# Pooling windows moved from VectorE adds to TensorE matmuls, and the input loaded tile by tile, in a hybrid decoder trunk

## The chip, the cores and the metric

The kernel runs on all 8 cores of one Trainium2 chip. Each core works on two of the 16 sequences and shares nothing with the others but the memory. The time is the device time in microseconds of the slowest core, for one launch. The profile is one execution, taken on the slowest core (core 6), where nothing else is said.

## What is computed

Input x is (16, 2048, 1024) in float32. The trunk has a pooling layer with a feed-forward block, then an attention layer with a second feed-forward block, then a last RMSNorm. The part that the change touches is the first layer's token mixer:

```python
def multiscale_pool(h, w_pool, scale):
    cs = jnp.concatenate([jnp.zeros((B, 1, D), jnp.float32), jnp.cumsum(hf, axis=1)], axis=1)
    for g, w in enumerate(POOL_WINDOWS):        # (2, 4, 8, 16), 256 channels each
        lo = jnp.maximum(t + 1 - w, 0)
        cnt = jnp.minimum(t + 1, w)
        mean = (cs[:, 1:, sl] - cs[:, lo, sl]) / cnt
        diffs.append(mean - hf[:, :, sl])
    y = jnp.einsum('bsgc,gce->bsge', d, w_pool)
    return y * scale

x = x + multiscale_pool(rmsnorm(x, norm_g[0, 0]), pool_w[0], pool_scale[0])
x = x + conv_ffn(rmsnorm(x, norm_g[0, 1]), ...)     # then attention, the second FFN, the last norm
```

Each channel takes the mean over its last 2, 4, 8 or 16 positions minus the token itself, and a 256x256 matrix per group mixes the result. The first w-1 positions of a sequence divide by their own count.

## The kernel before

**Layout.** A core keeps one whole sequence in SBUF, transposed: `xT`, 8 chunks of 128 channels by 2048 positions, float32. All stages work on it in place. Everything else lives in one arena whose buffers are laid over one another stage by stage: the pooling buffers, the feed-forward buffers (`hT` in the first 16 KB of a partition, `actb` in the next 44 KB, then work buffers and weights), the attention buffers, and the output buffer `ost` (8 chunks of 512 positions, 16 KB from the arena's start, one copy).

**Order of the work.** The program is written out in Python, one instruction after the other. A small scheduler (`Sched`) puts each on its engine's queue in the order of the calls and adds a semaphore wait wherever byte ranges overlap. So each engine runs in strict program order, and aliased buffers in the arena make waits too. For each of the two sequences `s`, `_main` does:

1. Load: 8 DMAs of 1 MB each on SyncE's queue (group `xin`), one per channel chunk. Their completion value is set to the last one's, so whoever needs any of xT waits for all 8 MB. Then POOL's queue gets the load of the pooling matrices (`pwb`), which has a cast from float32 to bfloat16, as every weight load has. Behind it stand the first `wup` loads of the feed-forward block.
2. Pooling, four tiles of 512 positions (`ti`). `norm_rstd` squares the eight chunks on ACT (into `sq`), adds them up over channels with eight matmuls against a matrix of ones, and makes 1/rms with a Ln and an Exp on ACT. DVE then writes the normed tile with eight scalar_tensor_tensor (`stt`) into `hb` (528 columns: 16 of the tile before, copied by ACT, and 512 new). DVE makes the window sums by doubling: 1, 2, 3 and 4 adds for the windows 2, 4, 8 and 16, each over two chunks, and one `stt` per group that scales, subtracts and writes `dT` in bfloat16. PE multiplies `dT` by the pooling matrices (16 matmuls), and DVE adds each of the 8 results into xT. The banks 2 to 7 of PSUM rotate.
3. `ffn(0)`: two halves of 1024 positions; 22 chunks of up-projection with a convolution on ACT and DVE and a gate, then the down-projection.
4. Keys, values, queries and attention, tile by tile, then `ffn(1)`.
5. Last norm, four tiles: `norm_rstd`, eight `stt` into `ost[0]`, and eight output DMAs of 256 KB on SyncE's queue. Since `ost` has one copy, a tile's `stt` wait for the output DMAs of the tile before. After the fourth tile the next sequence's load is issued, which needs xT free.

The helper lines in the profile are L372 (`mm`), L377 and L379 (`act`), L383 (`stt`), L387 (`tt`), L395 (`cp` on ACT), L176 (every DMA). Names of tiles: "arena" is any buffer of the arena, "sqs" the squares, "lnb" and "rstd" the norm's, "csts" the constant matrices.

## Time and profile before

| what | value |
|---|---|
| runs shown | 4250.79 and 4491.87 us, median 4371.33 us |
| profiled execution, its own time | 4250.78 us |
| its span on core 6, from first to last instruction | 4249.1 us |
| spans of the 8 cores | 4231.8 to 4249.1 us |
| mean granted TensorE clock | 0.913 to 0.919 of full |
| PE busy | 3432.8 us, 81% |
| DVE, ACT, POOL busy | 46%, 52%, 16% |
| HBM read, written, per core | 430.49 MB, 16.78 MB |

The span and the execution's own time lie 1.7 us apart, so what is saved in the span is saved in the time. The busy shares are means over stages that have different limits: the feed-forward blocks and attention keep PE busy, while the start, the pooling stages and the passage from the first sequence to the second do not. The profile gives a chain of waits (what released what, back from the last instruction), a timeline of each engine, tables of stretches with the granted clock, and the packets of each DMA queue. Queue q0 (software_dynamic) carries what POOL issues, q1 (hardware_dynamic) what SyncE issues.

### The profile page before, as it was taken

What the parts mean: (1) busy time and instruction counts of PE and PEld (TensorE: products, weight loads), DVE (VectorE), ACT (ScalarE), POOL (GpSimd) and SP (SyncE); (2) the same over time, 40 slices, a digit from 0 to 9 for tenths busy, and PEclk for the clock granted to TensorE, in tenths of its full rate; (3) what the DMA queues carried; (4) which work ended last, traced back from release to release, by engine and by line L of the source; (5) the groups of instructions that cost most, each with busy time, mean ns of one, the idle gap of its engine ahead of it and who ended that gap; (6) DMA issues with size and microseconds to landing.
All of it is one profiled execution on the core that took longest, in us unless ns stands there. A gap on an engine that the chain in (4) does not pass through costs nothing.

```text
span 4249.1 us, 51237 instructions; the slowest of 8 cores (4231.8 to 4249.1 us)
## 1 busy us (share of the span) xinstructions
PE 3432.8 (81%) x15702; PEld 1441.1 (34%) x16000; DVE 1941.5 (46%) x2252; ACT 2195.0 (52%) x3944; POOL 663.7 (16%) x647
## 2 busy tenths in 40 slices
PE   1499998677787889999814999986777879799997
PEld 0144444232333224444301444442323233244443
DVE  4873653433314126547258727434332241274563
ACT  1262761637392885448212618516464929753581
POOL 0042230010101003314100413210000010032230
PEclk9699999889898999999857999998989989999998
DMA  4044434231304004344530443351313040143434
GB/s 113 5 75 68 68 63 74 35 65 16 65 1 72 8 6 83 62 77 74 111 118 8 77 79 60 60 82 27 59 23 58 1 80 1 25 73 66 74 64 120
DMA packets 79317, 243.92 MB, mean 57 GB/s; under 512 B 8912, under 2 KB 9040, under 8 KB 77008
## 3 DMA queue, kind: packets, MB, share of 16 engines
q0 software_dynamic: 67248, 206.70, 29.2%
q1 hardware_dynamic: 11808, 33.93, 2.4%
q8 instruction: 140, 2.29, 0.2%
q14 instruction: 121, 0.99, 0.1%
HBM read 430.49 MB, written 16.78 MB: 105 GB/s over the span
## 4 chain that ended last, share of the span: by engine, by line
PE 68%; ACT 11%; DVE 9%; issue 5%; DMA 5%; POOL 1%; SPq 0%; ACTq 0%; DVEq 0%; POOLq 0%
PE PS L372 68%; ACT arena L377 5%; DVE arena L383 5%; DVE arena L387 3%; ACT arena L379 2%; ACT sqs L379 2%; DMA xTs<-xT 2%; DMA arena<-wv 1%; DMA arena<-wo 1%; DVE arena L396 1%; POOL arena L387 1%; ACT lnb L377 1%; ACT rstd L379 1%; DVE kq L666 0%; DMA outT<-arena 0%
## 5 line engine op out<-in xcount | busy, mean ns | idle before, releaser
L372 PE MATMUL PS<-arena 128*128 128x512 bf16 (+6 forms) x13425 | 3113.9, 379 | 477.5 <-DVE arena L383 246.5
L372 PEld LDWEIGHTS PS<-arena 128*128 128x128 bf16 (+1 forms) x13696 | 1293.9, 99 | 2256.0 <-issue 1114.8
L383 DVE SCALAR_TENSOR_TENSOR arena<-PS,vecs,arena 128x1022 f32<-128x1022 f32 x704 | 901.9, 1281 | 329.2 <-ACT arena L377 266.0
L377 ACT ACTIVATE arena<-PS,kq 128x512 bf16<-128x512 f32 (+3 forms) x1280 | 718.5, 633 | 70.8 <-PE PS L372 58.6
L377 ACT ACTIVATE arena<-PS,vecs 128x1024 f32<-128x1024 f32 x352 | 421.9, 1199 | 304.9 <-PE PS L372 304.6
L387 POOL TENSOR_TENSOR arena<-arena 128x1024 bf16<-128x1024 f32 x176 | 413.6, 2351 | 727.4 <-ACT arena L379 727.4
L372 PE MATMUL PS<-arena,csts 128*128 128x512 bf16 (+3 forms) x1278 | 447.3, 355 | 49.6 <-ACT arena L379 43.7
L387 DVE TENSOR_TENSOR xTs<-xTs,PS 128x512 f32<-128x512 f32 x192 | 132.0, 688 | 655.4 <-PE PS L372 655.4
L372 PE MATMUL PS<-sqs,csts 128*128 128x512 bf16 x487 | 171.0, 424 | 272.7 <-ACT sqs L379 266.1
L396 DVE COPY arena<-PS 128x512 f32<-128x512 f32 x128 | 82.5, 686 | 650.2 <-PE PS L372 650.2
L383 DVE SCALAR_TENSOR_TENSOR arena<-xTs,vec,rstd 128x512 bf16<-128x512 f32 (+1 forms) x384 | 258.0, 746 | 181.0 <-ACT rstd L379 158.7
L379 ACT ACTIVATE sqs<-arena 128x512 bf16<-128x512 bf16 x192 | 122.8, 640 | 393.3 <-PE PS L372 209.6
L377 ACT ACT_TABLE_LOAD x8 | 10.3, 1283 | 598.2 <-PE PS L372 598.2
L379 ACT ACTIVATE arena<-arena 128x512 f32<-128x512 f32 (+1 forms) x368 | 298.7, 834 | 19.0 <-DVE arena L383 10.4
L176 POOL DMA_DIRECT2D arena<-wo x64 | 33.8, 528 | 1218.1 <-PE PS L372 1208.7
L387 DVE TENSOR_TENSOR arena<-arena 128x512 f32<-128x512 f32 (+4 forms) x216 | 183.4, 876 | 87.6 <-ACT arena L379 80.6
L379 ACT ACTIVATE sqs<-xTs 128x512 bf16<-128x512 f32 x320 | 170.1, 613 | 88.2 <-DMA xTs<-xT 88.2
L377 ACT ACTIVATE arena<-uh,arena,vecs 128x1 f32<-128x1 f32 x528 | 185.1, 382 | 34.5 <-ACT arena L377 2.2
L176 POOL DMA_DIRECT2D arena<-wup x176 | 101.2, 579 | 629.9 <-PE PS L372 624.6
L377 ACT ACTIVATE lnb<-PS,vec 128x512 f32<-128x512 f32 x40 | 27.5, 687 | 330.5 <-PE PS L372 330.4
L372 PEld LDWEIGHTS PS<-sqs,csts 128*128 128x128 bf16 x512 | 50.5, 99 | 412.2 <-issue 388.6
L396 DVE CAST arena<-PS 128x512 bf16<-128x512 f32 (+1 forms) x192 | 114.4, 596 | 130.1 <-PE PS L372 129.4
(41 smaller groups left out, 962.9 us busy)
## 6 DMA issues: line engine op xcount, KB each, us to landing
arena<-wup POOLq DMA_DIRECT2D x176, 512.0 KB, 5.1
arena<-wdn POOLq DMA_DIRECT2D x64, 704.0 KB, 7.3
xTs<-xT SPq DMA_DIRECT2D x16, 1024.0 KB, 19.2
arena<-wk POOLq DMA_DIRECT2D x64, 256.0 KB, 4.3
arena<-wv POOLq DMA_DIRECT2D x32, 512.0 KB, 7.0
arena<-wq POOLq DMA_DIRECT2D x64, 256.0 KB, 5.1
arena<-wo POOLq DMA_DIRECT2D x64, 256.0 KB, 4.2
outT<-arena SPq DMA_DIRECT2D x64, 256.0 KB, 2.8
```

The source lines that it names most:

```text
L176: return e.dma_start(out=out_ap, in_=in_ap)
L372: S.op("pe", lambda e: e.matmul(out.ap, lhsT=lhsT.ap, rhs=rhs.ap, start=start, stop=stop), reads=[lhsT, rhs], writes=[out])
L377: f = lambda e: e.activation(out=out.ap, in_=in_.ap, func=func, bias=apof(bias), scale=apof(scale))
L379: f = lambda e: e.activation(out=out.ap, in_=in_.ap, func=func, bias=bias, scale=scale)
L383: return S.op(eng, lambda e: e.scalar_tensor_tensor(out=out.ap, in0=in0.ap, scalar=apof(scalar), in1=in1.ap, op0=op0, op1=op1), reads=[in0 ...
L387: return S.op(eng, lambda e: e.tensor_tensor(out=out.ap, in0=in0.ap, in1=in1.ap, op=op), reads=[in0, in1], writes=[out])
L396: return S.op(eng, lambda e: e.tensor_copy(out=out.ap, in_=in_.ap), reads=[in_], writes=[out])
```

## The change

Four things are edited.

1. **Window sums on PE.** `hb` becomes bfloat16. For each chunk `cc` of a group with window w, PE runs w matmuls of 128x128 by 128x512 that accumulate in one PSUM bank: the stationary matrix is the identity times 1/w - 1 for shift 0, and times 1/w for the others; the moving operand is `hb` read from column 16 - j on. That makes 2 x (2+4+8+16) = 60 matmuls per tile. ACT casts each of the 8 banks into `dT`. The wide DVE adds and the scaling `stt` are gone. The constants grow from 3 to 11 matrices.
2. **The first positions.** For tile 0 alone, DVE computes the first 16 positions in float32 on narrow buffers (`hfx`, `tA`, `tB`) and overwrites the first w-1 columns of `dT`.
3. **The load of x** is cut by tile of 512 positions: 32 DMAs of 256 KB (rows of 2 KB) in four groups `xin0` to `xin3`, and a tile waits only for its own group. For the second sequence, the 8 loads of a tile are issued right behind the 8 output DMAs of the same tile in the last norm of the first sequence.
4. **Places in the arena.** The pooling buffers are smaller, so `pwb` moves from byte 67072 to byte 34816 of a partition, which is where chunks 9 and 10 of `actb` lie. `l01` now shares `lnb`, and an unused buffer is dropped.

```diff
--- before.py
+++ after.py
@@ -281,7 +281,7 @@
-    cst_d = dt_in("cst", [128, 3, 128])
+    cst_d = dt_in("cst", [128, 11, 128])
...
-        cst = S.sbuf("csts", [3, 128], BF16)
+        cst = S.sbuf("csts", [11, 128], BF16)
...
-        ARENA_BYTES = 124 * 1024
+        ARENA_BYTES = 123 * 1024
@@ -326,11 +326,10 @@
-        hb = [bp.take("hb%d" % i, [8, 528], F32) for i in range(2)]
-        tA = bp.take("tA", [2, 528], F32)
-        tB = bp.take("tB", [2, 528], F32)
-        tC = bp.take("tC", [2, 528], F32)
-        tD = bp.take("tD", [2, 528], F32)
+        hb = [bp.take("hb%d" % i, [8, 528], BF16) for i in range(2)]
+        hfx = bp.take("hfx", [8, 32], F32)
+        tA = bp.take("tA", [2, 32], F32)
+        tB = bp.take("tB", [2, 32], F32)
         dT = [bp.take("dT%d" % i, [8, 512], BF16) for i in range(2)]
         pwb = bp.take("pwb", [4, 2, 256], BF16)
...
@@ -478,14 +472,22 @@
+        def load_x(s_, tiles=(0, 1, 2, 3)):
+            for ti_ in tiles:
+                xl = [S.dma("sp", xT.v(c, slice(512 * ti_, 512 * ti_ + 512)).ap, xT_d[s_, c, :, 512 * ti_:512 * ti_ + 512], "xin%d" % ti_,
+                            writes=[xT.v(c, slice(512 * ti_, 512 * ti_ + 512))]) for c in range(8)]
+                for o in xl:
+                    o.val = xl[-1].val
+
         def _main():
           for s in range(NSEQ):
-              xl = [S.dma("sp", xT.v(c).ap, xT_d[s, c], "xin", writes=[xT.v(c)]) for c in range(8)]
-              for o in xl:
-                  o.val = xl[-1].val
+              if s == 0:
+                  load_x(0)
...
@@ -499,29 +501,30 @@
-                  for g, w in ((3, 16), (0, 2), (2, 8), (1, 4)):
...
-                      if ti == 0:
+                  for gi, w in enumerate((2, 4, 8, 16)):
+                      for cc in (2 * gi, 2 * gi + 1):
+                          pd = gps(512, banks=(2, 3, 4, 5, 6, 7))
+                          for j in range(w):
+                              mm(pd, cst.v(3 + 2 * gi + (1 if j else 0)), hbc.v(cc, slice(16 - j, 528 - j)), j == 0, j == w - 1)
+                          cp(dTc.v(cc), pd, eng="act")
+                  if ti == 0:
+                      memset(hfx.v(slice(0, 8), slice(0, 16)), 0.0)
+                      for c in range(8):
+                          stt(hfx.v(c, slice(16, 32)), xT.v(c, slice(0, 16)), g32(C_NG + c), rb.v(slice(0, 16)), ALU.mult, ALU.mult)
+                      for g, w in enumerate((2, 4, 8, 16)):
...
@@ -803,6 +806,8 @@
                   out_dmas.extend(od)
+                  if s + 1 < NSEQ:
+                      load_x(s + 1, (ti,))
...
@@ -844,7 +849,10 @@
-    cst = np.zeros((128, 3, 128), np.float32)
+    cst = np.zeros((128, 11, 128), np.float32)
+    for gi, w in enumerate((2, 4, 8, 16)):
+        cst[:, 3 + 2 * gi, :] = np.eye(128, dtype=np.float32) * (1.0 / w - 1.0)
+        cst[:, 4 + 2 * gi, :] = np.eye(128, dtype=np.float32) * (1.0 / w)
```

What is cut out there: the old loop of adds, whose body is in the listing above, and the same adds on 32 columns that fill the new `ti == 0` block.

On ACT, from the Exp of tile 0 to the norm of tile 1. Before (names: "arena<-arena 128x8x16" is the copy of the 16 carried columns):

```order
L379 ACTIVATE sqs<-xTs 128x512 x8
L377 ACTIVATE lnb<-PS,vec 128x512 [waits s_pe,s_act]
L379 ACTIVATE rstd<-lnb 128x512 [waits s_act]
L395 COPY arena<-arena 128x8x16 [waits s_dve]
L379 ACTIVATE sqs<-xTs 128x512 x8
```

After, from the Exp of tile 0 on:

```order
L373 ACTIVATE rstd<-lnb 128x512 [waits s_act]
L389 CAST arena<-PS 128x512 [waits s_pe] x8
L389 COPY arena<-arena 128x8x16 [waits s_dve]
L373 ACTIVATE sqs<-xTs 128x512 [waits d_xin1]
L373 ACTIVATE sqs<-xTs 128x512 x7
L371 ACTIVATE lnb<-PS,vec 128x512 [waits s_pe,s_act]
L373 ACTIVATE rstd<-lnb 128x512 [waits s_act]
```

Eight casts out of PSUM now stand ahead of the next tile's squares, which before came right after the Exp and the copy.

On SyncE's queue, the load of the first sequence to the outputs of the second. Before:

```order
L176 DMA xTs<-xT 128x2048 x8
L176 DMA outT<-arena 128x512 [waits s_dve] x32
L176 DMA xTs<-xT 128x2048 [waits d_xin,s_act]
L176 DMA xTs<-xT 128x2048 [waits s_act] x7
L176 DMA outT<-arena 128x512 [waits s_dve] x32
```

After, up to the third tile's load for the second sequence:

```order
L176 DMA xTs<-xT 128x512 x32
L176 DMA outT<-arena 128x512 [waits s_dve] x8
L176 DMA xTs<-xT 128x512 [waits s_act] x8
L176 DMA outT<-arena 128x512 [waits s_dve] x8
L176 DMA xTs<-xT 128x512 [waits s_act] x8
L176 DMA outT<-arena 128x512 [waits s_dve] x8
L176 DMA xTs<-xT 128x512 [waits s_act] x8
```

The 8 loads of a tile now stand between the outputs of one tile and those of the next.

On POOL's queue, the end of the first sequence's second feed-forward block: the last two `wdn` loads, the pooling matrices and the first `wup` loads for the second sequence. Before:

```order
L176 DMA arena<-wdn 128x2816 [waits d_wdn0,s_pe]
L176 DMA arena<-wdn 128x2816 [waits d_wdn1,s_pe]
L176 DMA arena<-pw 128x2048 [waits s_pool]
L176 DMA arena<-wup 128x2048 [waits d_wup0]
L176 DMA arena<-wup 128x2048 [waits d_wup1]
L176 DMA arena<-wup 128x2048 [waits d_wup2]
```

After:

```order
L176 DMA arena<-wdn 128x2816 [waits d_wdn0,s_pe]
L176 DMA arena<-wdn 128x2816 [waits d_wdn1,s_pe]
L176 DMA arena<-pw 128x2048 [waits s_pool,s_pe]
L176 DMA arena<-wup 128x2048 [waits d_wup0]
L176 DMA arena<-wup 128x2048 [waits d_wup1]
L176 DMA arena<-wup 128x2048 [waits d_wup2]
```

The load of the pooling matrices has a wait on PE besides that on POOL, and the five `wup` loads stand behind it in the queue.

## Rows read from the trace of the kernel before

**Rows 1.** The page: shares of the chain that ended last, by engine.
```profile
PE 68%; ACT 11%; DVE 9%; issue 5%; DMA 5%; POOL 1%; SPq 0%; ACTq 0%; DVEq 0%; POOLq 0%
```

**Rows 2.** Chain of waits, 0 to 450 us: start us, us, what.
```profile
7.48 44.23 DMA xTs<-xT
...
58.45 5.40 DVE arena L383 x8
...
205.30 10.74 PE PS L372 x49
```

**Rows 3.** Timeline of DVE, 100 to 205: start us, us, instruction, [idle before].
```profile
124.63 5.39 DVE L383 SCALAR_TENSOR_TENSOR arena<-xTs,vec,rstd 128x512 f32<-128x512 f32 x8 [2.15 <-ACT rstd L379]
...
148.20 5.78 DVE L383 SCALAR_TENSOR_TENSOR xTs<-PS,vecs,xTs 128x512 f32<-128x512 f32 x8
155.84 5.39 DVE L383 SCALAR_TENSOR_TENSOR arena<-xTs,vec,rstd 128x512 f32<-128x512 f32 x8 [1.86 <-ACT rstd L379]
...
188.50 5.39 DVE L383 SCALAR_TENSOR_TENSOR arena<-xTs,vec,rstd 128x512 bf16<-128x512 f32 x8 [2.72 <-ACT rstd L379]
```

**Rows 4.** Timelines of PE and ACT in the pooling stages.
```profile
121.08 1.89 PE L372 MATMUL PS<-sqs,csts 128*128 128x512 bf16 x7
...
2230.91 5.28 PE L372 MATMUL PS<-arena 128*128 128x512 bf16 x12 [7.17 <-DVE arena L383]
...
130.31 4.26 ACT L379 ACTIVATE sqs<-xTs 128x512 bf16<-128x512 f32 x8
```

**Rows 5.** ACT's groups by form: shapes xcount | busy us, mean ns | idle.
```profile
L379 ACT ACTIVATE arena<-PS 128x512 f32<-128x512 f32 x128 | 69.4, 601 | 2.0 <-PE PS L372 2.0
...
L395 ACT COPY arena<-arena 128x128 f32<-128x128 f32 x6 | 1.8, 298 | 33.5 <-DVE arena L383 33.5
```

**Rows 6.** Stretches where the first FFN begins; last columns: PEclk, DMA share, GB/s.
```profile
194.00:196.00 2.00, 0.20 (x1) 0.14 (x2) 1.20 (x2) 0.63 (x1) 0.00 (x0) 0.85 0.00 0
196.00:198.00 2.00, 2.00 (x6) 0.65 (x5) 2.00 (x4) 0.00 (x0) 0.00 (x0) 0.50 0.00 0
198.00:200.00 2.00, 2.00 (x9) 0.81 (x8) 2.00 (x4) 0.00 (x0) 0.00 (x0) 0.79 0.00 0
```

**Rows 7.** Loads of xT issued from 2.2 to 2.8 us: issue times, times to landing.
```profile
L176 SPq DMA_DIRECT2D xTs<-xT x2: 424/428/432, 2.0 to 2.4; - x2
...
DMA to landing us min/median/max: 11.9/15.1/18.4
```

**Rows 8.** DMA queues, 15 to 20 us: packets, MB, share of 16 engines.
```profile
q1 hardware_dynamic: 113, 0.80, 54.3%
q0 software_dynamic: 113, 0.42, 49.2%
```

**Rows 9.** The load of the constants at the start: KB, us to landing.
```profile
csts<-cst POOLq DMA_DIRECT2D x1, 96.0 KB, 8.9
```

**Rows 10.** Queues alone: q0 at 2095 to 2100, q1 (outputs) at 2117 to 2120.
```profile
q0 software_dynamic: 289, 1.05, 105.2%
...
q1 hardware_dynamic: 567, 1.04, 105.1%
```

**Rows 11.** POOL's timeline, 2060 to 2320.
```profile
2082.64 0.54 POOL L176 DMA_DIRECT2D arena<-pw  x1
2083.15 2.66 POOL L176 DMA_DIRECT2D arena<-wup  x5
```

**Rows 12.** Timeline between the sequences, 2095 to 2200.
```profile
2094.79 5.78 PE L372 MATMUL PS<-arena 128*128 128x512 bf16 x26
...
2105.18 5.39 DVE L383 SCALAR_TENSOR_TENSOR arena<-xTs,vec,rstd 128x512 f32<-128x512 f32 x8 [3.82 <-ACT rstd L379]
...
2114.42 5.39 DVE L383 SCALAR_TENSOR_TENSOR arena<-xTs,vec,rstd 128x512 f32<-128x512 f32 x8 [3.85 <-DMA outT<-arena]
...
2173.97 5.39 DVE L383 SCALAR_TENSOR_TENSOR arena<-xTs,vec,rstd 128x512 f32<-128x512 f32 x8 [29.74 <-ACT rstd L379]
```

**Rows 13.** Chain of waits, 2295 to 2330: start us, us, what.
```profile
2304.48 4.17 ACT sqs L379 x8
```

40 lines of the change are left out of this document (14 added, 26 removed).

## The prediction, made before the changed kernel was run

> **What bounds the kernel now.** I read the page first. PE is busy for 81% of the span (in the table) and has 68% of the chain that ended last [rows 1], so most of the time is dense matmul, which this change leaves alone. What is to be had lies where PE is not on the chain. The chain of waits in order of time shows these places. At the start one DMA wait of 44.23 us ends at 51.7 us, before any work on x. Then come the pooling tiles, where DVE carries the chain, and from about 205 us on there are only pieces of 10.74 us with 49 matmuls each [rows 2]: 0.22 us a matmul at full clock.
>
> The timeline of DVE shows a tile's anatomy [rows 3]. The normed tile takes 5.4 us from 124.63. The window sums fill all that lies between 130.0 and 148.2, 18.2 us. The adds into xT take 5.8 us, then DVE waits 1.9 us for the next tile's rstd. The period is 155.84 - 124.63 = 31.2 us, and DVE idles only in those 2 us. The four tiles of the first sequence run from 51.7 us to the feed-forward block's first stt at 188.5 us, 136.8 us [rows 2, 3]. Those of the second run from 2173.97 - 6.7 = 2167.3, where 6.7 us is the way from landed x to the first stt (58.45 - 51.7), to 2304.5, 137.2 us [rows 12, 13].
>
> The last place is the passage between the sequences. The outputs begin with the stt at 2105.18, and each further tile waits for the outputs of the one before (3.85 us at 2114.42). All of x is loaded after the last of them, and pooling starts at 2173.97 [rows 12].
>
> **A pooling tile after the change.** Removed: 18.2 us of DVE work on the path. Added: 60 matmuls and 8 casts. At the tile's first stt (time 0 here), chunk k is ready at 0.75 + 0.67 k us. The first chunks have only 2 matmuls each, so PE is at first fed by DVE.
>
> The clock matters here. The best likeness in the trace is the start of the first feed-forward block: squares at ACT's pace, a short idle time, then a dense burst. There the granted clock fell just before 196, stood at 0.50 until about 198.8, and was back at full by 200; so some 3 us of the burst ran at 1.2 GHz [rows 6]. At that level a matmul takes 5.28 / 12 = 0.44 us [rows 4]. I take the same for each tile: 7 matmuls in the first 3 us from 0.8 on, then 53 x 0.22 = 11.7 us. The windows end at W = 3.9 + 11.7 = 15.6 us.
>
> From W to the next tile's first stt everything goes through ACT, because its queue has the casts ahead of the squares. Last cast 0.6 us after a 0.1 us hop, priced by the nearest read of 512 PSUM columns, 601 ns; copy of the carried columns 0.3 [rows 5]; eight squares 4.26; the last ones-matmul 0.3; then from the end of the ones-matmuls (122.97) to the stt (124.63) 1.7 us [rows 3, 4]. Sum 7.2 us. The 16 pooling matmuls (3.5 us) and DVE's adds (5.8 us from W + 0.5, done at W + 6.3) are hidden beneath that. With the cover gone they would cost no more than what they exceed 7.2 us by, which is nothing. So the path turns from DVE to PE plus ACT, and the period is 15.6 + 7.2 = 22.8 us, against 31.2.
>
> Tile 0 has extra narrow DVE work, 27 instructions. At 0.3 us each, the price of ACT's small copy [rows 5], they take 8 us behind the 5.4 us of stt and end before W; only the last one waits for the last cast, and it holds DVE's first add up by 0.3 us, still beneath the ACT path. I cost it at nothing; without the cover it would be 8 us per sequence.
>
> Each sequence is then 6.7 + 4 x 22.8 = 97.9 us. Saved: 136.8 - 97.9 = 38.9 us and 137.2 - 97.9 = 39.3 us, together 78.2.
>
> What the trace doesn't show is a matmul whose moving operand starts on an odd bfloat16 column, as 30 of the 60 do. Lower bound: no extra cost. Upper bound: two passes, 30 x 0.22 = 6.6 us a tile. I take nothing, as every matmul of this kernel with bfloat16 runs at one column per clock. The clock's bounds are that it never falls (W = 14.2: chunk 3 at 3.8, then 48 x 0.22 less overlap) and that it never rises (60 x 0.44 + 0.8 = 27.2).
>
> **The load at the start.** The first norm now needs 2 MB instead of 8. How soon these land depends on who shares the DMA engines: the constants, pwb and five wup loads are on q0 at the same time. From 15 to 20 us each queue moved 113 packets, though q1's are 8 KB and q0's are 4 KB as written [rows 8]. The constants say the same: 128 rows of under 1 KB needed 8.9 us [rows 9], about as long as the large rows beside which they stood. So the queues take turns by row, whatever the row's size. The new rows are 2 KB, a quarter, and lose by that. q0 has 7 loads of 128 rows, 896; x's first tile has 1024. A 2 KB row alone takes 3 us / 512 = 5.9 ns, a q0 row alone 5 us / 257 = 19.5 ns (the small packets left out) [rows 10]; a pair of large rows takes 5 us / 113 = 44 ns [rows 8]. A new pair is then 25 to 30 ns, and 896 pairs are 23 to 27 us, plus 128 x 5.9 ns, from 4.5 us on (issue at 2.0 to 2.4 [rows 7], and some 2 us to the first rows, an assumption): landing at 28 to 33 us. I take 31. If x kept its present rate, two loads of 1 MB, landing at 2.4 + 18.4 = 20.8 us [rows 7], would be the answer. Saved: 51.7 - 31 = 20.7 us, with 18 and 31 as ends. The other tiles follow at 6 us each, earlier than their norms need them.
>
> The Trainium skill, page "DMA: Bandwidth & Descriptors", section "Queues, rings and completion order", states that each DMA engine goes round robin over its queues by packet, a packet being several descriptors. By this rule small rows lose their share as I have it, and the landing is 31 us; by a fair division of bytes it would be 21. The trace bears the rule out for rows of 8 and 4 KB, and no row of it has 2 KB on one side.
>
> **Between the sequences.** Two edits work against each other here. The loads of the next x now ride between the outputs: 7 portions of 2.1 MB (four outputs, three loads) have to pass before the last output has landed, which frees the arena's start for hb. At 1.04 MB in 3 us [rows 10] that is 7 x 6.0 = 42 us from 2106; with 1.5 us for the landing and 0.7 us per tile for the handover it gives about 2152. Bubbles are few, as a tile's stt (5.4 us) runs while a load (6 us) passes.
>
> Against this stands the place of pwb. Before, the load of pwb went out at 2082.64 and five wup loads behind it [rows 11], and they were over as the outputs began. Now pwb lies on chunks 9 and 10 of actb, so its load waits for the last down-projection group, half a group before the end of the run of matmuls that starts at 2094.79 and ends at 2100.6 [rows 12]: about 2098. Behind it in POOL's queue wait the wup loads. That is 768 rows at 19.5 ns, 15 us; about 360 rows can pass before 2106, and 400 are left, 8 to 10 us of engine time in front of or among the outputs. I take 9: hb's first stt at 2161 instead of 2173.97, 13 us saved. The ends are 22 (no collision) and 0 (each of the three handovers stretched by 4 us, the wait that outputs show now).
>
> **Sum.** 78.2 + 20.7 + 13 = 112 us. From the profiled execution's own 4250.8 us this gives 4139 us. The two runs shown are 5.7% apart; their median, 4371.3, stands for neither, and my number is to be held against the lower one.
>
> **Rivals.**
> *Faster still:* the clock doesn't fall between tiles (1.4 us a tile, 11 us in all), or x shares by bytes (10 us more). 4118 to 4129 us. For it: the ones-matmuls keep PE going in the gap. Against: they did so ahead of the feed-forward block as well, and it fell [rows 6].
> *The loads hardly help:* outputs and inputs in one queue delay one another, and the wup burst hits the first output. Start 10 us, passage -5 us, pooling as forecast: 4250.8 - 78 - 5 = 4168 us. For it: the single ost buffer, whose waits are in rows 12 already.
> The Trainium skill, same page, section "Measured (HBM->SBUF, 128 partitions, SWDGE, issued from GpSimd)", has a rule against the change here: batch transfers to 1 MiB or more for 75% of peak. By its 2 us of fixed cost a load of 256 KB would take 2.6 us alone, an estimate from the page. Eight in a row would be 21 us instead of 6, and this rival would be the likely one; yet the outputs have just this size and moved 1.04 MB in 3 us.
> *The clock stays low:* if every gap drops it and the sparse start keeps it down, W = 27.2 and the period 34.4 us, 3.2 above now; with the loads' 34 us the sum is 4250.8 - 34 + 8 x 3.2 = 4242 us. Against: the burst of rows 6 recovered in 3 us.
> *Slower than before:* reading hb at shifted, odd columns slows the matmuls. The place is the window burst, the price is 480 matmuls times the excess. It decides from 112 / 480 = 0.23 us of excess, a mean of 0.45 us, on; at two passes for the odd half, at the low clock, the mean is 0.66 us and the time 4139 + 480 x 0.44 = 4350 us. With two passes at full clock it would be 4139 + 53 = 4192 us. Nothing in the profile speaks for it.
>
> **How the numbers follow.** Forecast 0.65; faster still 0.18; loads hardly help 0.08; clock stays low 0.04; shifted reads 0.05, split between its two prices. The likeliest's own range is 4120 to 4160: 1 us a tile either way, 3 for the start, 9 for the passage. For 8 times in 10 I take 4112 to 4175, which leaves out the low clock, the shifted reads and a part of the extremes. A difference of 2% is about what a measurement of this kernel can tell from none, here 4165.8. Below it lie the forecast (nearly all), the faster case and a little of the third: 0.84. Within 2%: 0.13. Slower by more: 0.03.
>
> **What would show each step right or wrong.** The chain should show PE and ACT in a pooling tile and a period near 22.8 us. The window matmuls should take 0.22 us after the first 3 us, with the clock at 0.5 only there. Squares of tile 0 should start near 31 us, with equal packet counts on q0 and q1 until then. With the 60 us that are saved by then, pwb's load should go out near 2098 - 60 = 2038, and the second sequence's first stt near 2161 - 60 = 2101. The prediction is wrong if window matmuls average above 0.3 us, if a tile waits for its xin group after tile 0, or if the feed-forward and attention stages change at all.

## The result, and the profile after

| | before | after |
|---|---|---|
| time, median of all runs | 4357.6 us (10 runs) | 4162.1 us (11 runs) |
| lowest time | 4248.8 us | 4160.0 us |
| profiled execution, its own time | 4250.8 us | 4165.9 us |
| its span (slowest core) | 4249.1 us, core 6 | 4164.3 us, core 4 |
| mean of the eight cores' spans | 4238.9 us | 4153.8 us |

The ratio is 0.9778, with a 95% interval from 0.9753 to 0.9802: the changed kernel is 2.2% faster, and since the interval reaches just past 0.98 this comparison alone does not decide whether it is more than 2%. The medians of the table stand further apart because some executions had half of their cores at a lower granted clock, and these are left out of the ratio and of all that follows. The time of 4162 us lies inside the range of 4112 to 4175, but 2 us above the likeliest case's own 4120 to 4160. The gain is 87 to 89 us where 112 were forecast.

The page of the changed kernel, its busy times and the shares of the chain that ended last:

```profile
PE 3557.0 (85%) x16480; PEld 1484.4 (36%) x16480; DVE 1809.2 (43%) x2178; ACT 2231.3 (54%) x4008; POOL 663.7 (16%) x647
...
PE 74%; ACT 10%; DVE 5%; DMA 5%; issue 5%; POOL 1%; SPq 0%; ACTq 0%; DVEq 0%; POOLq 0%
```

PE has risen by 124 us of busy time and DVE's share of the chain has fallen from 9% to 5%; DMA has kept its 5% [rows 1]. That last number is the first hint at what fell short: DMA waits on the chain were to shrink.

**A pooling tile.** The chain of waits of the changed kernel, from the end of tile 0's windows to tile 1's (start us, us, what):

```profile
61.08 0.30 ACT arena L389
61.38 4.17 ACT sqs L373 x8
...
65.69 0.39 PE PS L366
...
66.22 0.70 ACT lnb L371
67.00 0.64 ACT rstd L373
67.73 0.76 DVE arena L377
...
69.95 12.29 PE PS L366 x56
```

This is the forecast's path, link by link: the windows on PE, then the copy of the carried columns, eight squares, the last ones-matmul, Ln and Exp, all in ACT's order. DVE's timeline gives the period:

```profile
43.92 5.39 DVE L377 SCALAR_TENSOR_TENSOR arena<-xTs,vec,rstd 128x512 bf16<-128x512 f32 x8 [35.84 <-ACT rstd L373]
...
67.73 5.39 DVE L377 SCALAR_TENSOR_TENSOR arena<-xTs,vec,rstd 128x512 bf16<-128x512 f32 x8 [0.98 <-ACT rstd L373]
...
89.45 5.39 DVE L377 SCALAR_TENSOR_TENSOR arena<-xTs,vec,rstd 128x512 bf16<-128x512 f32 x8 [1.25 <-ACT rstd L373]
...
112.60 5.39 DVE L377 SCALAR_TENSOR_TENSOR arena<-xTs,vec,rstd 128x512 bf16<-128x512 f32 x8 [1.26 <-ACT rstd L373]
...
135.80 5.39 DVE L377 SCALAR_TENSOR_TENSOR arena<-xTs,vec,rstd 128x512 bf16<-128x512 f32 x8 [1.06 <-ACT rstd L373]
```

The periods are 23.8, 21.7, 23.2 and 23.2 us, a mean of 23.0; before it was 31.2 [rows 3]. The last row is the feed-forward block's first `stt`, which came 130.0 us after the first pooling one and now comes 91.9 us after it.

The granted clock explains why tile 1 differs from the others. First the two bursts in PE's timeline, tile 1's and tile 2's, then the stretches at their starts (PEclk, DMA share and GB/s are the last three columns):

```profile
68.63 13.60 PE L366 MATMUL PS<-arena,csts 128*128 128x512 bf16 x60 [2.56 <-DVE arena L377]
...
90.35 15.03 PE L366 MATMUL PS<-arena,csts 128*128 128x512 bf16 x60 [2.56 <-DVE arena L377]
```
```profile
68.00:70.00 2.00, 1.23 (x5) 0.33 (x6) 2.00 (x4) 0.59 (x1) 0.00 (x0) 1.00 0.00 0
...
90.00:92.00 2.00, 1.58 (x5) 0.52 (x6) 2.00 (x4) 0.58 (x1) 0.00 (x0) 0.75 0.00 0
92.00:94.00 2.00, 2.00 (x7) 0.66 (x5) 2.00 (x4) 0.77 (x2) 0.00 (x0) 0.50 0.00 0
```

Tile 2 has some 3 us at 0.50, that is 1.2 GHz, and the rest at 2.4; its 60 matmuls need 15.0 us. In tile 1 the clock did not fall after the same idle time of 2.56 us, and they need 13.6 us, 0.227 us each. It is so on all eight cores: exactly one of the tiles 1 to 3, not the same one on each, has a burst of 13.6 us, and the other two have 15.0 to 15.3. Half of these 60 start on an odd bfloat16 column, and at this mean there is no room for a cost of that.

**The passage between the sequences.** POOL's rows and then DVE's, in the timeline from 2040 to 2140:

```profile
2048.92 0.53 POOL L176 DMA_DIRECT2D arena<-pw  x1 [16.09 <-PE PS L366]
2049.44 2.65 POOL L176 DMA_DIRECT2D arena<-wup  x5
...
2055.37 5.39 DVE L377 SCALAR_TENSOR_TENSOR arena<-xTs,vec,rstd 128x512 f32<-128x512 f32 x8 [3.82 <-ACT rstd L373]
...
2081.46 5.39 DVE L377 SCALAR_TENSOR_TENSOR arena<-xTs,vec,rstd 128x512 f32<-128x512 f32 x8 [20.70 <-DMA outT<-arena]
...
2093.94 5.39 DVE L377 SCALAR_TENSOR_TENSOR arena<-xTs,vec,rstd 128x512 f32<-128x512 f32 x8 [7.10 <-DMA outT<-arena]
...
2111.22 5.39 DVE L377 SCALAR_TENSOR_TENSOR arena<-xTs,vec,rstd 128x512 f32<-128x512 f32 x8 [11.89 <-DMA outT<-arena]
...
2122.99 5.39 DVE L377 SCALAR_TENSOR_TENSOR arena<-xTs,vec,rstd 128x512 bf16<-128x512 f32 x8
```

Before, `pw` and the five `wup` loads went out 22.5 us ahead of the first output `stt` [rows 11, 12]; now they go out 6.5 us ahead of it, and the first handover of `ost` waits 20.70 us instead of 3.85. From the first output `stt` to the second sequence's first pooling `stt` it was 68.8 us [rows 12] and is 67.6 us. The loads of x no longer stand at the end of this path, but the outputs have taken up all that this freed.

**The ledger**, core 6 before against core 4 after, in us:

| stretch | before | after | saved | forecast |
|---|---|---|---|---|
| start to the first pooling `stt` | 58.5 | 43.9 | 14.5 | 20.7 |
| pooling, sequence 1 (`stt` to feed-forward `stt`) | 130.0 | 91.9 | 38.2 | 38.9 |
| rest of sequence 1 (to the first output `stt`) | 1916.7 | 1919.6 | -2.9 | 0 |
| passage | 68.8 | 67.6 | 1.2 | 13 |
| pooling, sequence 2 | 130.6 | 91.8 | 38.9 | 39.3 |
| rest of sequence 2, to the end | 1944.5 | 1949.5 | -5.0 | 0 |
| sum | 4249.1 | 4164.3 | 84.9 | 112 |

The pooling stages are as forecast. The passage lacks 12 us, the start 6, and the rests give back 8. Over all eight cores the rest of sequence 1 is on the mean 0.9 us longer (1910.0 against 1909.0, with 17 us between the cores), so most of the 2.9 comes from comparing two different cores. The rest of sequence 2 is longer on the mean as well, 1948.4 against 1943.3 us, and most of that is the last norm, from its first `stt` to the end: 38.4 against 34.6 us.

### The profile page after: what moved, and what is told of

Its sections match the earlier page's. It is cut to its first block, busy times and chain, and to the rows that moved or that the text cites. A ratio compares the mean times of both kernels' runs of the same rounds, so it can differ in the third digit from the quotient of the medians.

```text
span 4164.3 us, 52750 instructions; the slowest of 8 cores (4147.6 to 4164.3 us)
## 1 busy us (share of the span) xinstructions
PE 3557.0 (85%) x16480; PEld 1484.4 (36%) x16480; DVE 1809.2 (43%) x2178; ACT 2231.3 (54%) x4008; POOL 663.7 (16%) x647
## 4 chain that ended last, share of the span: by engine, by line
PE 74%; ACT 10%; DVE 5%; DMA 5%; issue 5%; POOL 1%; SPq 0%; ACTq 0%; DVEq 0%; POOLq 0%
PE PS L366 74%; DVE arena L377 3%; ACT arena L371 3%; ACT sqs L373 2%; ACT arena L373 2%; DMA arena<-wo 1%; DMA outT<-arena 1%; DMA arena<-wv 1%; DMA xTs<-xT 1%; DVE arena L390 1%; POOL arena L381 1%; ACT lnb L371 1%; ACT rstd L373 1%; DVE kq L669 0%; SPq L176 0%
## 5 line engine op out<-in xcount | busy, mean ns | idle before, releaser
L366 PE MATMUL PS<-arena 128*128 128x512 bf16 (+3 forms) x13696 | 3127.0, 377 | 281.3 <-DVE arena L377 102.6
L366 PE MATMUL PS<-arena,csts 128*128 128x512 bf16 (+1 forms) x1760 | 568.3, 371 | 76.5 <-DVE arena L377 49.3
L366 PE MATMUL PS<-sqs,csts 128*128 128x512 bf16 x512 | 182.0, 431 | 230.3 <-ACT sqs L373 224.5
L377 DVE SCALAR_TENSOR_TENSOR arena<-xTs,vec,rstd 128x512 bf16<-128x512 f32 (+2 forms) x400 | 260.2, 725 | 157.7 <-ACT rstd L373 105.7
L366 PEld LDWEIGHTS PS<-arena,csts 128*128 128x128 bf16 x1760 | 175.1, 100 | 202.7 <-issue 134.3
L389 ACT CAST arena<-PS 128x256 bf16<-128x256 f32 (+1 forms) x128 | 61.1, 477 | 221.6 <-PE PS L366 221.3
```

The lines of the kernel that those rows point to most:

```text
L366: S.op("pe", lambda e: e.matmul(out.ap, lhsT=lhsT.ap, rhs=rhs.ap, start=start, stop=stop), reads=[lhsT, rhs], writes=[out])
L377: return S.op(eng, lambda e: e.scalar_tensor_tensor(out=out.ap, in0=in0.ap, scalar=apof(scalar), in1=in1.ap, op0=op0, op1=op1), reads=[in0 ...
L389: return S.op("act", lambda e: e.copy(out=out.ap, in_=in_.ap), reads=[in_], writes=[out])
```

## The experiments

Where a mean is named it is over the eight cores of the profiled execution, and start, pooling, passage and last norm without a core are such means: the changed kernel has 44.1 us to the first `stt`, 91.6 us of pooling per sequence, 68.1 us of passage and 38.4 us of last norm in sequence 2 by this measure, the kernel before 57.5 us to the first `stt` and 69.1 us of passage. Up to the last one each kernel's time is that of a single execution, so a microsecond or two of it says nothing.

### 1. The place of pwb

```diff
+        bp.off = 67072
         pwb = bp.take("pwb", [4, 2, 256], BF16)
```

> The changed kernel with pwb alone moved back to byte 67072, so that its load and the five wup loads go out before the last FFN group ends. The passage, from the first sequence's first stt of the last norm to the second's first stt of pooling, is 67.6 us on the slowest core of the changed kernel (67 to 71 on all). Theory collision (the wup rows stand between the first outputs' rows): the wait before the second tile's stt falls from 20.7 us to 4 to 8, the passage to 55 to 58 us, the time by 9 to 12 us. Rival (loads between the outputs, all on engines that are 100% busy, set the pace whatever else goes): the passage stays at 64 us or more. All else as in the changed kernel: start 43.9, pooling 92 us.

Measured: 4149.5 us, passage 55.1 us, start and pooling about as before the edit (43.4 and 91.6 us). POOL's and DVE's rows of this kernel:

```profile
2030.71 0.54 POOL L176 DMA_DIRECT2D arena<-pw  x1
2031.23 2.66 POOL L176 DMA_DIRECT2D arena<-wup  x5
...
2053.26 5.39 DVE L378 SCALAR_TENSOR_TENSOR arena<-xTs,vec,rstd 128x512 f32<-128x512 f32 x8 [3.82 <-ACT rstd L374]
...
2065.92 5.39 DVE L378 SCALAR_TENSOR_TENSOR arena<-xTs,vec,rstd 128x512 f32<-128x512 f32 x8 [7.27 <-DMA outT<-arena]
```

`pw` goes out 22.5 us ahead again and the first handover waits 7.27 us instead of 20.70. So the collision is real and costs 13 us, where the forecast had 9. Without it the passage is still 55 us, where the forecast's engine-bound 42 plus handovers gave 47 (2152 less 2105.2). In this stretch the DMA engines of core 2 were full (columns as above):

```profile
2050.00:2095.00 45.00, 12.95 (x25) 2.50 (x24) 17.05 (x26) 17.74 (x32) 0.00 (x0) 0.50 1.02 299
```

### 2. All of x behind the last output

```diff
-                  if s + 1 < NSEQ:
-                      load_x(s + 1, (ti,))
+                  if s + 1 < NSEQ and ti == 3:
+                      load_x(s + 1)
```

> The changed kernel with the second sequence's 32 loads issued behind the last output instead of between the outputs; pwb stays at its new place. Theory collision: the first output is as late as before, so the four tiles of the last norm take some 34 + 10 us, the first tile of x then lands 8 us behind, and 6.7 us on pooling starts: passage 58 to 60 us. Rival (the interleaving is what costs): the passage falls to 50 to 55 us, since only 8 MB of outputs and 2 MB of input are ahead of pooling instead of 14.7 MB. If neither holds and the outputs with wup alone are the cost, it stays at 65 us.

Measured: 4163.6 us, passage 68.0 us. Both theories missed; nearest is the third case, in which the outputs with `wup` alone are the cost, and that had 65. DVE's rows on core 2:

```profile
2071.95 5.39 DVE L377 SCALAR_TENSOR_TENSOR arena<-xTs,vec,rstd 128x512 f32<-128x512 f32 x8 [18.25 <-DMA outT<-arena]
...
2103.21 0.17 DVE L393 MEMSET arena<- 128x128 bf16 x1 [6.97 <-DMA outT<-arena]
2118.54 5.39 DVE L377 SCALAR_TENSOR_TENSOR arena<-xTs,vec,rstd 128x512 bf16<-128x512 f32 x8 [15.17 <-ACT rstd L373]
```

The `wup` burst alone makes the first handover 18.25 us long; the two later ones, without loads of x between the outputs, waited 3.92 and 4.21 us, as before the change. The last outputs had landed at 2103.2, where the MEMSET stands, and x's first tile behind them landed at 2111.8, another 8.6 us for 2.1 MB; then 6.7 us pass until the `stt`, as before. The collision theory had these last two links right (8 and 6.7 us) and the four output tiles too short: it had 34 + 10 = 44 us, and they took 54.9 (2048.3 to 2103.2). Before the change they took 38.9 already, from 2105.18 to the MEMSET of that kernel at 2144.07, and the first handover adds 14.4 to this. Loads of x between the outputs and loads behind them come out equal here, with the collision in both.

### 3. The first weights held back until x has landed

```diff
+              if s == 0:
+                  tt(uh.v(0), xT.v(7, slice(0, 2)), xT.v(7, slice(0, 2)), ALU.add, eng="pool")
```

It stands behind the DMA of `pw`. POOL waits for x's first tile there, and the `wup` loads wait behind it; the result of the addition is not used.

> The changed kernel with the first five wup loads held back by one tiny POOL add that reads the last chunk of x's first tile; constants and pwb stay ahead. Theory turns by row (each row of 2 KB waits for a q0 row of 8 KB read): only 256 q0 rows are left beside the 1024 of x, which then take 5 to 7 us + 6 us: squares of tile 0 at 16 to 19 us instead of 37.2, the time 18 to 21 us shorter. Rival (the start is limited by the memory that eight cores read at once, 2 KB rows being slow in themselves): squares at 24 us or later. The FFN starts 92 us later in any case, so wup isn't missed.

Measured on core 2, timeline from 15 us:

```profile
19.96 4.26 ACT L373 ACTIVATE sqs<-xTs 128x512 bf16<-128x512 f32 x8 [12.93 <-DMA xTs<-xT]
20.02 0.19 POOL L381 TENSOR_TENSOR uh<-xTs 128x2 f32<-128x2 f32 x1 [17.28 <-DMA xTs<-xT]
...
20.46 2.69 POOL L176 DMA_DIRECT2D arena<-wup  x5 [0.24 <-issue]
```

The squares start at 20.0 us, 1 us later than the expected 16 to 19; in the changed kernel they start at 37.25 us. So 17 us of its start are the turns that x's rows take with the `wup` rows. The first `stt` came between 25.9 and 26.7 us on all eight cores. Of this kernel only the start is read.

### 4. The windows on PE without the new loads

The load of x is put back as 8 DMAs of 1 MB, all behind the last output, and `pwb` to its old place.

> The window sums on PE alone: x is loaded in 8 DMAs of 1 MB as before the change, behind the last output, and pwb stays at byte 67072. Both theories: pooling 92 us per sequence instead of 130, so 76 to 78 us less than the kernel before; start at 57 to 59 us (first stt) and passage 68 to 70 us as before. Time near 4173 us. If so, the load edits together are worth only what is left, 9 to 13 us.

Measured: 4183.0 us, 68 below the 4250.8 of before and 10 above what was expected. Pooling is 91.5 us in both sequences as expected, which saves 77 us on the mean. Against the kernel before, the first `stt` comes 1.8 us later (59.3), the passage is 3.0 us longer (72.1), the last norm of sequence 2 1.5 us longer (36.0), and the feed-forward and attention stages together 4.5 us, of 3818; that makes 66 us of the mean span. Why these grew was not looked into. Beside experiment 1, which has `pwb` at the same place, this also prices the loads by tile without a collision: 72.1 against 55.1 us of passage.

### 5. Loads of x with rows of 8 KB

x lies tile by tile in memory and in SBUF (`[NSEQ, 4, 128, 8, 512]`), so that a tile is two DMAs of 1 MB whose rows are 8 KB, instead of eight of 256 KB with rows of 2 KB.

> The changed kernel with x laid out tile by tile in memory and in SBUF, so that a tile comes in 2 DMAs of 1 MB with rows of 8 KB instead of 8 with rows of 2 KB; all else as in the changed kernel, outputs too. Theory (queues take turns by row, and short rows are slow by themselves): squares of tile 0 start at 19 to 22 us instead of 37.2, as the first two loads of 1 MB did before the change; the passage falls from 68 to 58 to 63 us, since three loads of 2.1 MB in it take 6 to 7 us each instead of 8 to 10. Rival (the memory is short for eight cores at once, whatever the rows): squares at 20 us as well, by the turns, but the passage stays at 66 us or more.

Measured: 4144.4 us. On core 4 the squares start here, beside queues that take turns from 10 to 15 us (packets, MB, share of 16 engines):

```profile
22.10 4.27 ACT L382 ACTIVATE sqs<-xTs 128x512 bf16<-128x512 f32 x8 [15.13 <-DMA xTs<-xT]
```
```profile
q1 hardware_dynamic: 111, 0.78, 53.3%
...
q0 software_dynamic: 110, 0.39, 49.3%
```

The changed kernel in the same stretch:

```profile
q0 software_dynamic: 214, 0.76, 80.6%
...
q1 hardware_dynamic: 213, 0.39, 24.2%
```

In both stretches each queue moves the same count, whatever the size of the rows. With 8 KB rows x gets 0.78 MB of 1.17 in these 5 us, with 2 KB rows 0.39 of 1.15, and the weights, which nothing waits for yet, get the rest. The total is the same. In the passage the edit brought 2.3 us (65.8 against 68.1), which is the rival's side: there the length of the loads' rows hardly matters.

### 6. Two output buffers

```diff
+        bp.off = 67072
...
-        ost = [bo.take("ost%d" % i, [8, 512], F32) for i in range(1)]
+        ost = []
+        for off_ in (38912, 71168):
+            bo.off = off_
+            ost.append(bo.take("ost%d" % len(ost), [8, 512], F32))
...
-                  ob = ost[0]
+                  ob = ost[ti % 2]
```

Each buffer has its own semaphore, and neither lies on `hb`, so the next sequence's first normed tile needn't wait for the last outputs.

> The changed kernel with pwb at byte 67072 and two output buffers, placed where neither the pooling buffers nor the early wup loads lie, each with its own semaphore. Then pooling of the second sequence waits for x's first tile and for DVE, no longer for the last output. Theory (the passage is a chain of outputs and loads in one full queue, and pooling hangs on its end): passage 33 to 40 us instead of 55 with pwb alone moved, time 15 to 22 us below that kernel. Rival (the DMA engines are full, so that what is taken off here comes back as a later wait for x's second tile or for outputs): the passage or the pooling stage after it keeps 10 us or more of the gain; pooling of the second sequence above 98 us instead of 92.

Measured: 4115.5 us, passage 32.4 us, and 34 us below experiment 1 where 15 to 22 were expected. DVE's rows on core 4:

```profile
2052.53 5.39 DVE L381 SCALAR_TENSOR_TENSOR arena<-xTs,vec,rstd 128x512 f32<-128x512 f32 x8 [3.89 <-ACT rstd L377]
2058.93 5.39 DVE L381 SCALAR_TENSOR_TENSOR arena<-xTs,vec,rstd 128x512 f32<-128x512 f32 x8 [1.02 <-ACT rstd L377]
2065.44 5.39 DVE L381 SCALAR_TENSOR_TENSOR arena<-xTs,vec,rstd 128x512 f32<-128x512 f32 x8 [1.12 <-ACT rstd L377]
2082.64 5.39 DVE L381 SCALAR_TENSOR_TENSOR arena<-xTs,vec,rstd 128x512 f32<-128x512 f32 x8 [11.81 <-DMA outT<-arena]
...
2088.09 5.26 DVE L381 SCALAR_TENSOR_TENSOR arena<-xTs,vec,rstd 128x512 bf16<-128x512 f32 x8
```

Three tiles follow one another at ACT's pace; only the fourth still waits for an output. Pooling in sequence 2 is still 91.2 us, so the transfers that now run beside it cost it nothing. The last norm of the second sequence went from 38.4 to 28.9 us too. Against experiment 1 that is 22.7 + 9.6 = 32.3 us of the 34.0 measured; the expectation had left the last norm out. The engines are as full as ever:

```profile
2050.00:2090.00 40.00, 16.63 (x34) 3.64 (x36) 23.53 (x37) 24.29 (x44) 0.00 (x0) 0.67 0.99 277
```

The same transfers go on at a share of 0.99; what went is that DVE and the next sequence wait for the last of them.

### 7. The new loads without the windows

The kernel before, with the edits to the load of x alone; its `pwb` is at its old place.

> The kernel before with the load edits alone (32 loads by tile, the second sequence's between the outputs); windows on DVE, pwb at byte 67072. Theory collision: without the moved pwb the loads are worth 14 us at the start (first stt at 43 to 44) and 12 to 15 us in the passage (55 to 57 us instead of 69), pooling 130 us: time 4221 to 4225 us. Rival (in the changed kernel the passage is lost by something else than pwb's place, such as bfloat16 hb or PE's new order): the passage is 65 us or more here.

Measured: 4219.5 us, first `stt` at 42.3 us, passage 53.9 us, pooling 130 us. Start and passage are 1 us or so better than expected. So the loads by tile bring 31 us by themselves and the windows alone 68 (experiment 4), 99 together; against the lowest time of before, 2 us lower, it is 29 and 66, or 95. The whole change brings 89 (87), and with `pwb` at its old place 101 (99) (experiment 1). The parts add up within 2 to 4 us once the collision is out, and what the whole change lacks beside experiment 1, 12.6 us, is the collision.

### 8 and 9. The next tile's norm inside the windows

Since ACT and the Ln and Exp between two tiles cost 7.2 us, the squares of the next tile were put among the casts. In the first try the squares stood behind the fourth cast, and the ones-matmuls, the Exp and DVE's eight `stt` behind the seventh chunk:

```diff
+                          if cc == 3:
+                              squares(512 * (nt % 4))
+                          if cc == 6:
+                              norm_rest(rstd[nt % 2], nt % 2)
+                              if nt < 4:
...
```

> The changed kernel with the next tile's squares on ACT behind the fourth cast, its ones-matmuls on PE behind the seventh chunk's windows, and its normed tile on DVE meanwhile; the first FFN's first norm as well. Theory (after the change a tile is 15.6 us of windows plus 7.2 us of ACT's order, with PE idle in most of the 7.2): the period falls from 22 to 23 us to 18 to 19 (60 + 16 + 8 matmuls of 0.22 us), pooling from 92 to 74 to 80 us per sequence, the time by 26 to 36 us. Rival (the windows wait for banks or for DVE, or the clock): the period stays above 21 us.

Measured: 4164.2 us, pooling 93.2 and 93.6 us, nothing gained. PE's timeline on core 4 shows two new waits:

```profile
67.49 6.53 PE L366 MATMUL PS<-arena 128*128 128x512 bf16 x16 [5.66 <-DVE arena L381]
...
93.85 1.25 PE L366 MATMUL PS<-arena 128*128 128x512 bf16 x4 [1.87 <-DVE xTs L377]
```

The period from tile 1 on is 21.0 us, 2 us less than in the changed kernel. There DVE's queue has the eight `stt` of the next tile ahead of the adds that free the banks, so the last pooling matmuls wait for banks, and the next windows behind them. Tile 0 takes back what this gains: its narrow work stands behind those eight `stt` on DVE (65.4 to 71.9 us), the pooling matmuls wait 5.66 us for it, and the 16 of them then need 6.53 us, at a granted clock of 0.50 from 68 to 72, where the changed kernel's need 3.62.

In the second try the squares stand behind the second cast, the ones-matmuls behind the sixth chunk, and most of tile 0's narrow work ahead of the windows with a small buffer of its own (`tF`).

> As e8, with the next tile's squares already behind the second cast and its ones-matmuls behind the sixth chunk; the wide part of tile 0's first-position work moves ahead of the windows and only four narrow subtractions stay behind. In e8 the period was 21.0 us: rstd came 1.5 us before the windows' end, so the eight stt of the next normed tile stood on DVE ahead of the adds, and the pooling matmuls waited for banks. Theory (only that order was missing): the period falls to 18 to 19.5 us, pooling to 76 to 82 us per sequence instead of 92, the time to 4135 to 4145 us. Rival (DVE and ACT can't keep the pace, or PE is slower than 0.22 us a matmul in this mix): the period stays at 20.5 us or more.

Measured: 4132.9 us, pooling 78.8 us. DVE's rows on core 0:

```profile
75.28 5.39 DVE L378 SCALAR_TENSOR_TENSOR arena<-xTs,vec,rstd 128x512 bf16<-128x512 f32 x8 [7.05 <-ACT rstd L374]
...
93.39 5.39 DVE L378 SCALAR_TENSOR_TENSOR arena<-xTs,vec,rstd 128x512 bf16<-128x512 f32 x8 [6.93 <-ACT rstd L374]
```

The period is 18.1 us and DVE idles 7 us in it. A tile has 60 + 8 + 16 = 84 matmuls, and 84 by 0.219 us, the price of the dense pieces in [rows 2], is 18.4. From 75 to 93 us PE was busy without a gap, at a granted clock of 1.00: PE is what bounds the pooling stage now. So the 4.9 us a tile have two parts: the norm's way is hidden, and the low clock at a burst's start, worth 15.3 - 13.6 = 1.7 us where it falls, is gone.

### 10. Long rows for loads and outputs

`pwb` at its old place, x and the output tile by tile with rows of 8 KB, still one `ost`.

> The changed kernel with pwb at byte 67072, and x and the output both laid out tile by tile, with rows of 8 KB for loads and stores; one output buffer. Theory short rows (in the kernel with pwb alone moved, 14.7 MB took 55 us because rows of 2 KB are slow to read): passage 42 to 48 us, start as with long rows (first stt 27.6 us). Rival (eight cores' reads and writes together fill the memory): passage 52 us or more, though the start is the same. A second reason to stay high is that a DMA of four chunks can only start when four stt are done: some 2 us per tile, 8 in all, so 48 to 52 decides nothing.

Measured: 4133.8 us, passage 52.8 us against 55.1 with short rows (experiment 1). That lies in the rival's part, by less than 1 us. Core 6 over its passage:

```profile
2037.00:2089.00 52.00, 15.72 (x30) 3.03 (x29) 19.83 (x30) 20.17 (x37) 0.00 (x0) 0.53 0.94 292
```

Over their passages the eight cores moved 292 to 320 GB/s here at shares of 0.92 to 0.98, and 280 to 293 GB/s at 0.97 to 1.02 in experiment 1. So with long rows the engines did about a tenth more in their busy time, and were idle for part of it: an output DMA has four chunks and goes out only when four `stt` are done, as the expectation had warned. The run therefore shows that the whole edit is worth 2 us of the passage, and doesn't show what the length of the rows would be worth without these idle times. What limits the mix was not found.

### 11 and 12. All of it together

Experiments 3, 5, 6 and 9 in one kernel, with the outputs tile by tile as well.

> All that helped in one kernel: wup held back until x's first tile is there, x and output tile by tile in rows of 8 KB, two output buffers apart from the pooling buffers, pwb at byte 67072, and the norm of the next tile inside the windows of this one. Theory (the gains lie in different stages and add): first stt at 20 us or below, pooling 76 to 82 us, passage 30 to 34 us, last norm of the second sequence 8 us shorter; 4163 - 24 - 24 - 36 - 8 = 4071 us, 4060 to 4085. Rival (some of them pay the same wait twice, above all the norm and the output buffers): above 4090 us.

Measured: 4071.5 us, first `stt` 25.6, pooling 78.6, passage 30.2 us. The time is the expected 4071, but the parts are not: the start missed its 20 us, and gains 18.6 us instead of 24, while pooling and passage gain some 4 us more than expected. So the exact hit is luck. That was a single execution, so the same kernel ran again:

> The kernel with all steps together once more, unchanged, because its first comparison left one execution to read (4071.5 us). If that execution stands for the kernel, this one gives 4068 to 4075 us, a ratio of 0.958 to 0.960 to the kernel before (4247 to 4250 us) and 0.978 to 0.980 to the changed one (4162). The rival is that the denser pooling stages cost clock elsewhere (in that comparison several executions lay at 4172 to 4177 us, with one half of the cores at a granted clock of 0.91 to 0.92 and the other at 0.94): then the undisturbed time itself is 4100 to 4180 us and no execution repeats 4071. First stt 26 to 27 us, pooling 78 to 79 us per sequence, passage 30 us in either case.

Measured: 4070.8 us median of 7 runs (lowest 4067.6, five of them from 4067.6 to 4076.3), ratio to the kernel before 0.9583, with an interval from 0.9568 to 0.9598. Its DVE rows on core 2 give the three places again:

```profile
25.18 5.39 DVE L391 SCALAR_TENSOR_TENSOR arena<-xTs,vec,rstd 128x512 bf16<-128x512 f32 x8 [17.08 <-ACT rstd L387]
...
103.75 10.68 DVE L391 SCALAR_TENSOR_TENSOR arena<-xTs,vec,rstd 128x512 bf16<-128x512 f32 x16
...
2018.79 5.39 DVE L391 SCALAR_TENSOR_TENSOR arena<-xTs,vec,rstd 128x512 f32<-128x512 f32 x8 [3.89 <-ACT rstd L387]
...
2048.90 5.26 DVE L391 SCALAR_TENSOR_TENSOR arena<-xTs,vec,rstd 128x512 bf16<-128x512 f32 x8
```

Pooling is 103.75 - 25.18 = 78.6 us and the passage 30.1 us. By means over the cores the parts are 18.6 us for the start, 25.6 for both pooling stages, 36.9 for the passage (31.2 now) and 8.8 for the last norm (29.6), 89.9 together against the changed kernel; the times lie 4162.1 - 4070.8 = 91.3 us apart. It is the fastest of these kernels, and the rival, by which no execution would repeat the first time, is out: five of the seven did.

## What the prediction had right, and which steps failed

The step that failed is the passage: 13 us were to be saved there and 1.2 were. The start was mis-sized by 6 us, and the stages taken as unchanged gave back 8 us by the ledger. The largest part of the sum, the pooling stages, stands.

**The pooling tile: right.** The step "the path turns from DVE to PE plus ACT", 15.6 + 7.2 = 22.8 us, stands: the bursts are 15.7, 13.6, 15.0 and 15.3 us, and the periods less the bursts are 7.9 to 8.1, because the windows begin 0.9 us behind the `stt`, which the forecast had in W. 77.1 us were saved of the 78.2. The two terms taken at nothing held: shifted reads cost nothing, and tile 0's narrow work cost nothing (its period less its burst is 8.1 us, as in the others). The dip of some 3 us taken from [rows 6] came in two of the tiles 1 to 3 and not in the third. Tile 0 was low for longer: its matmuls start 0.43 us apart up to 49.9 us, for 5 us, which is the low level's price in [rows 4], though the view prints a clock of 1.00 there; the trace of this core has no record of the clock before 50.0. That the mean came out as forecast is in part these two cancelling. The rival of the low clock is out, since no burst took the 27 us that it had.

**The start: right mechanism, too few turns and too cheap.** "The queues take turns by row" held. The squares were put at 31 us and came at 37.25. The working had "896 pairs" at "25 to 30 ns". The changed kernel's two queues from 0 to 40 us:

```profile
q0 software_dynamic: 1008, 3.51, 53.6%
q1 hardware_dynamic: 2499, 4.42, 42.4%
```

q0 has 1008 packets and not 896. The 896 rows, the constants' among them, are all there; the other 112 are packets of 4 bytes, 16 for each of its 7 DMAs, and if each of them takes a turn, the working had left them out. And from 5 to 30 us it moved 851 of them (152, 214, 127, 163 and 195 in 5 us each, with q1 at 174, 213, 129, 158 and 195), 29.4 ns a pair: the upper end of my price, of which I took the middle. 1008 by 29.4 ns is 29.6 us from 4.5 on, 34 us, and some 3 us are left for x's last rows and the landing. Experiment 3 takes the turns away and measures their price, 17 us.

The Trainium skill, page "DMA: Bandwidth & Descriptors", section "Queues, rings and completion order", has the round robin of an engine over its queues; the equal counts in the fences above agree with it, now for rows of 2 KB beside 4 KB too.

**The passage: wrong in two terms.** One is "8 to 10 us of engine time in front of or among the outputs. I take 9": experiment 1 measures 13. The place of the loads was right (`pw` went out 6.5 us ahead of the first output `stt`, forecast 2098 against 2105.2), but of the burst's 15 us of engine time I took 6 as hidden, and only 2 were. The other is "7 x 6.0 = 42 us": 2.1 MB a portion at 347 GB/s, the rate of 3 us of outputs [rows 10]. Those 3 us were a good moment. The four outputs of the kernel before, on the same core:

```profile
2106.00:2144.00 38.00, 11.71 (x23) 2.39 (x23) 20.74 (x31) 15.50 (x29) 0.00 (x0) 0.51 0.77 230
```

That is 230 / 0.77 = 299 GB/s of busy engines, and 299 to 342 over the eight cores. Loads of 2 KB rows alone had 295 GB/s at 0.99 in experiment 2 (core 2, 2112 to 2130), and loads and outputs mixed 280 to 293 GB/s at 0.97 to 1.02 over the passages of experiment 1. At that rate 14.7 MB take 50 to 52 us and not 42, and the passage without the collision is 55 us and not 47. The two terms make 4 + 8 = 12 us, and 12 are missing. How much of the lower rate comes from mixing loads with outputs, and how much every full stretch of this length has, these runs don't separate. The rival "the loads hardly help" had the passage 5 us slower and the start 10 us faster, for 4168 us. The outcome of 4162 us lies between the two, nearer to the rival. Its mechanism, the `wup` burst at the first output and outputs and loads that delay one another, is what happened, at less than its price.

The times that the forecast gave for this place, `pw` at 2038 and the second sequence's first `stt` at 2101, came out as 2048.9 and 2123.0, late by what the start, the rest of sequence 1 and the passage lack. Its third sign, that the feed-forward and attention stages don't change, held as far as can be told: 1 us longer on the mean in each sequence, of 1909.

It had also quoted the Trainium skill, the same page's section "Measured (HBM->SBUF, 128 partitions, SWDGE, issued from GpSimd)", on batching to 1 MiB. Experiments 5 and 10 put this to the test with DMAs of 1 MB: 2.3 us in the passage each time. At the start experiment 5 gained 16 us, and that is the length of a row against the other queue's, as the equal counts show. The larger size with longer rows does spare engine time: the last norm of sequence 2 moved 290 GB/s at a share of 0.71 in experiment 12 (core 2) and 300 GB/s at 0.87 in experiment 6 (core 2). It is no shorter for that (29.6 and 28.9 us), and no run here parts the size of a DMA from the length of its rows. The page's rule didn't decide this case: with DMAs of 256 KB the engines were busy for 0.97 to 1.02 of the passage in experiment 1, so no fixed cost of each DMA left them idle.

**The rest: not forecast.** The last norm of sequence 2 is 3.8 us longer with nothing edited in it. It was 34.3 us in experiment 7, 36.0 in experiment 4, 38.5 in experiment 1 and 37.8 in experiment 5. So it is longer where the kernel has the windows on PE, longer still with the new loads as well. What is longer is the outputs' transfer: on core 6 the engines, busy for 0.71 of the time, moved 255 GB/s before (4216 to 4249), and busy for 0.72 moved 215 GB/s after (4109 to 4148). Why they moved less in the same busy time no run here says. The forecast put this term at nothing, as a stage without an edit.

## What to carry to other kernels

Work moved to an engine that was idle in its stage was worth just what its old place on the path cost, less the new path's own links; that sum could be made from the trace alone. Moving a buffer within an aliased arena can put a wait in front of a queue of prefetches: look at what stands behind the first load that waits, here 13 us for one line. Where queues take turns by row, short rows beside long ones lose their share, so hold back whatever nobody waits for yet. And price a long full stretch of DMAs by the rate over a stretch as long, not by the best 3 us of it; if it stays full, a second buffer apart from what comes next takes the wait off the path, as it did here for 32 us, in the passage and the last norm.

## What was not expected of the hardware

- In some stretches of 5 us the queues' turns are equal to a row or two: 213 and 214 packets (2 KB beside 4 KB rows), 195 and 195, 111 and 110 (8 KB beside 4 KB). In the others of the changed kernel's start they were 127 and 129, 163 and 158, 152 and 174.
- In the same kernel and after the same idle time of 2.56 us the granted clock fell to 0.50 in one tile and stayed at 1.00 in another; on each of the eight cores one of the tiles 1 to 3 was spared.
- Mixed loads and outputs moved 280 to 293 GB/s a core with 2 KB rows, the DMA engines at 0.97 to 1.02 of their time, and 292 to 320 GB/s with 8 KB rows at 0.92 to 0.98 (experiments 1 and 10).
- Loads of 256 KB right behind the last outputs took 8.6 us for 2.1 MB until they had landed, and the next 18 us of such loads moved 295 GB/s at 0.99 (experiment 2).
- The same four outputs moved 255 GB/s in one kernel and 215 in another at the same busy share of the DMA engines, 0.71 and 0.72.
